# A triangular inverse whose transpose is turned from it at each level

## The diff under test

The third product, of `Y` and `Pl`, is left out, and so is VectorE's subtraction from `Pl`. In place of them, at each level from 2 on, TensorE transposes the four tiles of `X` of a group into another bank behind that group's first product, and ScalarE copies the bank to `Pl`. The second product of a group waits for this copy too. At level 1 `Pl` is still the one that VectorE made.

```diff
                         last.then_inc(*te.filled(("ny", l, lev, g)))
+                        if lev > 1:
+
+                            pe.wait_ge(*te.take(("turn", l, lev, g)))
+                            ps = te.bank
+                            for i in range(4):
+                                last = nc.tensor.transpose(ps[:, i * P:(i + 1) * P], X[:, 4 * g + i, :], ident)
+                            last.then_inc(*te.filled(("turn", l, lev, g)))
                     for g in range(4):
+                        if lev > 1:
+                            pe.wait_ge(*c.empty(("turn", l, lev, g)))
                         pe.wait_ge(*c.empty(("ny", l, lev, g)))
...
-                        if lev < 5:
-                            pe.wait_ge(*te.take(("np", l, lev, g)))
-                            ps = te.bank
-                            for i in range(4):
-                                last = mm(ps[:, i * P:(i + 1) * P], Y[:, 4 * g + i, :], Pl[:, 4 * g + i, :], start=True, stop=True)
-                            last.then_inc(*te.filled(("np", l, lev, g)))
...
                         af(Y[:, 4 * g:4 * g + 4, :], ps[:, :].rearrange("p (a b) -> p a b", b=P), ACT.Copy).then_inc(*sc.emptied(("ny", l, lev, g)))
+                        if lev > 1:
+                            act.wait_ge(*c.full(("turn", l, lev, g)))
+                            ps = c.bank(("turn", l, lev, g))
+                            af(Pl[:, 4 * g:4 * g + 4, :], ps[:, :].rearrange("p (a b) -> p a b", b=P), ACT.Copy).then_inc(*sc.emptied(("turn", l, lev, g)))
...
-                        ins = tt(X[:, s4, :], X[:, s4, :], per(ps), ALU.subtract)
-                        if lev < 5:
-                            ins.then_inc(*ve.emptied(("nx", l, lev, g)))
-                            dve.wait_ge(*c.full(("np", l, lev, g)))
-                            ps = c.bank(("np", l, lev, g))
-                            ins = tt(Pl[:, s4, :], Pl[:, s4, :], per(ps), ALU.subtract)
-                            ins.then_inc(*ve.emptied(("np", l, lev, g)))
-                        else:
-                            ins.then_inc(*ve.emptied(("nx", l, lev, g)))
+                        tt(X[:, s4, :], X[:, s4, :], per(ps), ALU.subtract).then_inc(*ve.emptied(("nx", l, lev, g)))
```

## The program it belongs to

```python
def gated_delta_rule(q, k, v, beta, g):
    ...
    kb = kc * bc[..., None]
    m = jnp.where(strict, jnp.einsum('bnhid,bnhjd->bnhij', kb, kc) * decay, 0.0)
    rhs = jnp.concatenate([vc * bc[..., None], kb * jnp.exp(gc)[..., None]], axis=-1)
    sol = lax.linalg.triangular_solve(m, rhs, left_side=True, lower=True, unit_diagonal=True)
    u, w = sol[..., :dv], sol[..., dv:]
    ...
```

## The kernel as it stood

| | before |
|---|---|
| time, median of 3 runs (lowest to highest) | 3981.64 us (3976.42 to 3982.71) |
| the profiled execution: time, span | 3987.29 us, 3985.3 us |
| busy share of the span: TensorE, VectorE, ScalarE | 94%, 58%, 45% |
| mean granted TensorE clock | 0.968 |
| chain that ended last: TensorE, VectorE, ScalarE | 87%, 9%, 2% |
| the stretch from 274 to 340 us (first layer's inverse): TensorE, VectorE, ScalarE busy | 59.96, 37.19, 18.11 us |
| the same stretch: granted clock, share of the DMA engines | 1.00, 0.03 |

### Its profile

One profiled execution on the slowest core, in us unless ns is written; L12 is line 12 of the kernel. 1 busy time (PEld: TensorE's weight loads), 2 busy tenths in 40 slices (PEclk: granted clock), 3 DMA queues, 4 the chain that ended last, 5 costly groups with the idle time before them and its releaser, 6 DMA issues.

```text
span 3985.3 us, 62822 instructions
## 1 busy us (share of the span) xinstructions
PE 3752.7 (94%) x23922; PEld 3202.1 (80%) x23922; DVE 2318.2 (58%) x3659; ACT 1775.4 (45%) x2628; POOL 8.4 (0%) x16
## 2 busy tenths in 40 slices
PE   8999999999999999999688999999899999999998
PEld 7977779999987688999456999985787877776655
DVE  7565535656656554665445556533555555688887
ACT  6522344434542245343224344333344444577775
POOL 0000000000000000000000000000000000000000
PEclk9999999999999899999898999999899999999998
DMA  5431455454441344555110555531255555699996
GB/s 200 137 112 54 147 163 173 155 183 156 150 153 50 111 164 158 176 184 175 54 52 27 166 183 174 184 114 51 89 185 173 184 172 185 215 332 338 337 334 250
DMA packets 181883, 657.67 MB, mean 165 GB/s; under 512 B 20208, under 2 KB 22256, under 8 KB 181056
## 3 DMA queue, kind: packets, MB, share of 16 engines
q1 hardware_dynamic: 180576, 648.39, 48.6%
q0 software_dynamic: 1120, 6.67, 0.5%
HBM read 653.92 MB, written 1.05 MB: 164 GB/s over the span
## 4 chain that ended last, share of the span: by engine, by line
PE 87%; DVE 9%; ACT 2%; issue 2%; DMA 0%; DVEq 0%; POOL 0%; ACTq 0%; SPq 0%
PE bank L765 14%; PE bank L766 14%; PE bank L767 14%; PE bank L1126 5%; PE bank L1128 5%; PE bank L1127 5%; PE bank L1633 4%; PE bank L383 3%; PE bank L1150 3%; PE bank L1151 3%; PE bank L1152 3%; PE bank L590 1%; PE bank L348 1%; DVE moe_w_low L1249 1%; PE bank L611 1%
## 5 line engine op out<-in xcount | busy, mean ns | idle before, releaser
L1249 DVE TENSOR_TENSOR moe_w_low<-ring,moe_w_high 128x1024 fp32r<-128x1024 f32 x528 | 640.1, 1224 | 262.9 <-ACT moe_w_high L1189 254.7
L1189 ACT ACTIVATE moe_w_high<-ring 128x1024 fp32r<-128x1024 f32 x528 | 556.0, 1060 | 331.8 <-PE bank L1128 218.9
L802 DVE TENSOR_TENSOR gates_w_low<-ring,gates_w_high 128x1024 fp32r<-128x1024 f32 x244 | 297.7, 1223 | 224.2 <-ACT gates_w_high L787 224.2
L1126 PE MATMUL bank<-moe_w_high,picked_high 128*128 128x512 f32 (+4 forms) x968 | 390.8, 404 | 26.0 <-DVE moe_w_low L1249 26.0
L1128 PE MATMUL bank<-moe_w_high,picked_low 128*128 128x512 f32 (+4 forms) x968 | 383.7, 396 | 0.0
L1127 PE MATMUL bank<-moe_w_low,picked_high 128*128 128x512 f32 (+4 forms) x968 | 383.0, 396 | 0.0
L787 ACT ACTIVATE gates_w_high<-ring 128x1024 fp32r<-128x1024 f32 x244 | 257.0, 1056 | 253.1 <-PE bank L767 253.1
L765 PE MATMUL bank<-first_x_high,first_w_high 128*128 128x256 f32 x848 | 246.5, 291 | 1.3 <-DVE first_w_low L802 1.1
L766 PE MATMUL bank<-first_x_high,first_w_low 128*128 128x256 f32 x848 | 244.2, 288 | 0.0
L767 PE MATMUL bank<-first_x_low,first_w_high 128*128 128x256 f32 x848 | 243.8, 287 | 0.0
L1126 PEld LDWEIGHTS bank<-moe_w_high,picked_high 128*128 128x128 f32 (+4 forms) x968 | 164.9, 170 | 89.1 <-DVE moe_w_low L1249 32.3
(11 more groups left out here) (479 smaller groups left out, 9481.1 us busy)
## 6 DMA issues: line engine op xcount, KB each, us to landing
ring<-in_moe SPq DMA_DIRECT2D x528, 512.0 KB, 4.9
ring<-in_w_in SPq DMA_DIRECT2D x186, 512.0 KB, 3.4
ring<-in_w_ffn SPq DMA_DIRECT2D x132, 512.0 KB, 3.3
ring<-in_even_ffn SPq DMA_DIRECT2D x132, 512.0 KB, 3.3
ring<-in_mod_w SPq DMA_DIRECT2D x96, 512.0 KB, 3.4
ring<-in_w_branch SPq DMA_DIRECT2D x48, 512.0 KB, 3.4
ring<-in_w_mem SPq DMA_DIRECT2D x32, 512.0 KB, 3.4
ring<-in_even_in SPq DMA_DIRECT2D x20, 512.0 KB, 3.3
```

The costliest lines, as they stand in the source:

```text
L802: subtract(low[:, s % 3, :], ring[:, g % RING, :], high[:, s % 3, :], ALU.subtract)\
L1126: mm(out, xh, wh, start=i == 0, stop=False)
L1189: nc.scalar.activation(high[:, (s0 + q) % 3, :], ring[:, (g0 + q) % RING, :], ACT.Copy).then_inc(c.sem("high_ready"), 1)
L1249: tt(low[:, (s0 + q) % 3, :], ring[:, (g0 + q) % RING, :], high[:, (s0 + q) % 3, :], ALU.subtract)\
```

## A guess before measuring

TensorE was taken to set the pace in the inverse: 14.3 us out, 8.2 in, 6.1 us a layer gained, 12.2 in two, so 3981.6 - 12.2 = 3969.4 us. Predicted 3969.5 us, 8 in 10 between 3963 and 3977.

## Measured

The changed kernel took 3961.64 us, median of five runs (3958.61 to 3964.31); the kernel before, run beside it five times, took 3981.64 us.

The account below looks back on a forecast made before the run.

Parts of the forecast that it names:

- sixteen third products a layer: In TensorE's chain of the inverse, levels 1 to 4, four groups each: removing them saves 16 x 0.89 = 14.3 us.
- sixteen sets of transposes a layer: In TensorE's chain of the inverse, levels 2 to 5: sets of four transposes at 0.52 us add 8.2 us.
- the tail of a level: At the turn of a level TensorE stands still for VectorE's last subtraction and first mask, 0.69 + 0.70 us, unchanged.
- VectorE's lighter load: In the inverse, VectorE's other subtractions were hidden already, so dropping them brings nothing.
- ScalarE keeps up with twice the copies: In the inverse, ScalarE's copies take 1.2 us a group against TensorE's 1.41 us for two banks; no new wait.
- The rival: Between products transposes do not overlap and cost 272 ns each, 1.09 us a set: 6.3 us lost, 3988 us.
- the stages' gain alone would reach the end: Behind the inverse stage TensorE stays the chain, so the 12.2 us gain reaches the end: 3969.4 us.

## Afterwards

### Why the time fell further than predicted

The main cause of the measured gain is that TensorE turns four tiles of `X` in 0.44 us, where the third product, of `Y` and `Pl`, took 0.89 us for them: a transpose is one instruction of the engine, such a product two, and both stand 0.11 us apart. In the traces each of the two inverse stages fell from 57.13 to 49.88 us, 14.5 us in all. With the transposes made by products with the identity, and everything else of the change kept, the stages were 57.2 us again and the kernel took 3978.0 us, 0.9993 of the time before (0.9981 to 1.0004). The time fell further than by the stages because the same matmuls outside them took less time at a higher granted clock: 8.3 us less in the two traces, 3.4 us in the means.

Step by step:

- The forecast took sixteen third products a layer out of TensorE's chain at 0.89 us each, 14.3 us. That was right: they are gone from the chain and nothing waits in their place.
- It put in sixteen sets of transposes a layer at 0.52 us. This term was mis-sized. The price was half of the 1.03 us for which a run of eight, the first transposes of `X`, stood in the chain. From the second on these too end 0.11 us apart; the first ends 0.26 us behind the product before it, and that start-up was shared out over all sets. Behind the products of the changed kernel a set costs 0.44 us. Sixteen sets are 7.0 us and not 8.2, which makes 2 x 1.2 = 2.4 us more gain: some 14.5 in place of 12.2. By itself this would have left the time within the range.
- It let VectorE's subtraction and mask stand as the tail of a level. They do, 0.69 and 0.70 us, and VectorE's lighter load brought nothing measurable, as the kernel with the identity product shows.
- It held that ScalarE keeps up with twice the copies. It does: ScalarE waits for TensorE in this stretch, 26.5 us, and the second product starts right behind the last transposes. The rival, transposes that do not overlap and cost 1.09 us a set, did not come: in the new place they stand 0.11 us apart, as they did in their own run.
- It let the rest of the kernel take the time it took before, so that the stages' gain alone would reach the end. This step failed, and with it the range: 14.5 us from 3981.6 would have been 3967, within the range, and the median was 3961.64. The rest of the program is not constant to 5 us from execution to execution: 17 runs of the kernel before lie between 3972.55 and 3990.17 us, with a mean granted clock (the share of TensorE's full speed) of 0.967 to 0.972, and the time goes with it, 3.1 us for each 0.001. In six profiled executions, of five kernels, the parts outside the stages took 3871.0 and 3869.9 us at a clock of 0.968, 3862.7 and 3863.1 at 0.970, 3861.9 at 0.971 and 3854.4 at 0.973, with TensorE idle for 220 to 223 us in each. The part ahead of the first stage, which is the same code in all, took from 267.33 to 275.16 us. The ten runs of the changed kernel had a mean clock of 0.9714, the 17 of the kernel before 0.9703, which is 3.4 us; the first five of the ten, which gave the 3961.64 us, had 0.9708, which is 1.5.

The Trainium skill (TensorE: Matmul & The Clock Gate, Part 1) states that the gate's timing runs free of the kernel, so that one kernel has another number of slow matmuls from run to run. The 0.91 and 1.00 of one program agree with it. The Trainium skill states in Part 4 of that page (PE-mode transpose) that transposes do not bring the full clock on as products do. Here, with sets of four transposes between products, the granted clock of the stage was 1.00 as it was before, so no cost of that kind showed.

The mean over all runs fell by 20.4 us: 14.5 in the two stages, 3.4 by the clock, and 2.5 that are not located. A change in one layer alone also gives about 2 us more at equal clock (9 against 7.25). The profiles do not show it: at 0.970 the changed kernel and the one with products by the identity took the same time outside the stages, to 0.4 us, but single executions lie up to 2 us off the line through the six. Whether the 2.5 us belong to the change or to the rounding of the clock and the few runs stays open, as does whether the difference of 0.0011 in mean clock is chance. How far below the range the median fell is in part luck of the executions, and the same kernel's other five runs had 3957.86 us.

### What to carry to other kernels

Count TensorE's instructions before its matmuls: for these 4-byte tiles a transpose cost half of a product, so a transposed copy that is computed by a product of its own may be cheaper turned from its partner, if another engine has the time to copy it out. Price such a term from its repeat distance inside a busy stretch, not from a piece of the chain with a start-up in it. And widen a range by the spread of single executions: where the granted clock moves, two medians of five runs can differ by several us without any change: the changed kernel's own two were 3961.64 and 3957.86 us.

### What the runs showed that was not expected

The same 60 us of one program took 402 matmuls in one execution and 436 in another, with the same TensorE busy time of 54.07 us; for TensorE what differed was the granted clock, 0.91 and 1.00. And the kernel with the change in the first layer alone had single runs of 3958.3 and 3978.69 us at mean clocks of 0.974 and 0.968, a spread nearly three times the 7.25 us that its one shortened stage saves.
